# A third buffer for the weights of the modulation, in columns of x that are no longer read, and x loaded one piece a tile

## The chip, the cores and the metric

The kernel runs on all 8 cores of one Trainium2 chip. Each core works on its own part of the input; no core waits for another. The metric is the device time of the slowest core in microseconds, over one execution. Engines are called TensorE (PE in the rows), VectorE (DVE), ScalarE (ACT), GpSimd (POOL) and SyncE (SP).

## The reference

Two layers of a decoder. Each does, for rows `x` of width 1024 and a conditioning vector `c`:

```
mod = silu(c) @ w_ada + b_ada                 # six vectors of 1024: shift, scale, gate, twice
h = rmsnorm(x) * (1 + sc_a) + sh_a
q, k, v, zu, zv = split(h @ w_in)
a_out = attention(q, k, v)                    # window of 128, sinks, qk-norm, rotary
s_out = gelu(zu) * (causal 128x128 product of layernorm(gelu(zv)))
x = x + g_a * (concat(a_out, s_out) @ w_out)
h = rmsnorm(x) * (1 + sc_f) + sh_f
x = x + g_f * (conv-gated FFN of h, width 2816)
```

w_ada is 1024 x 6144 for each layer. The kernel cuts both layers' w_ada into 48 chunks of 256 columns (24 a layer); each chunk is 1 MB in HBM and 512 KB as bf16 in SBUF. A core has 2560 rows of x: 2432 of one sequence (with a lead-in that belongs to the other half of it) and 128 of 16 short sequences.

## The kernel before, in words

**Tiles and blocks.** x is kept transposed in SBUF for the whole kernel (`XT`, 128 partitions x 8 x 2560 f32). Attention goes over tiles of 256 columns, each two blocks of 128. Layer 0 has tiles of columns 0 to 255, 256 to 511 and so on; its first block (columns 0 to 127) only gives keys and values to the next one and is never changed. Layer 1 starts at column 128, and the FFNs at 255 and 384. So columns 0 to 127 are read for the last time when tile 0 of layer 0 has been squared and scaled.

**Order.** `layer_flow` writes one list of steps for each layer, and each engine walks it and does its own part of each step. A tile's step `sq` squares it (ScalarE, L797), `nrm` sums the squares by matmuls with ones, `xr` scales it (VectorE, L1011), `h` modulates it (L812). These steps for tile i+2 lie in the blocks of tile i. `wo` is the output projection (L694), `xh` is the layer norm that GpSimd applies (L1355, L1357).

**w_ada.** Chunks 0 to 7 are loaded at the start into buffers of their own. From chunk 8 on, two buffers take turns. A step `ada` multiplies one chunk (TensorE, 32 matmuls of 17 columns, `ps_pv<-sb_scT,sb_OV`). Layer 0 has two such steps in each block (chunks 8 to 35), layer 1 one (36 to 47). At the same step GpSimd waits until TensorE is through with chunk X and then issues the load of chunk X+2 (L1264). In every second block of a tile GpSimd's step comes behind its `xh` work for the next tile.

**x.** x is loaded in ten pieces of 256 columns. The first three are issued by GpSimd in the opening; the other seven by SyncE, all at once, when the third has landed (L1421 to L1423). Behind them SyncE issues the f32 identity matrix.

**Queues.** Loads with a cast (w_ada, w_in, w_out) are issued by GpSimd, whose queue also holds the masks and the first pieces of x; a later load starts behind the earlier ones. SyncE's queue is separate; both use the same 16 DMA engines.

Of the kernel before, what the change touches and what calls it, by code (L numbers as in the profile page):

```python
# [7 lines left out]
BF16 = mybir.dt.bfloat16  # L8
# [74 lines left out]
NPRE = 8  # L83
NUP = 2
NLATE = 36


def layer_flow(l):
# [175 lines left out]
def build_nc(values):  # L264
    nc = bass.Bass("TRN2", target_bir_lowering=False)
    I = {n: nc.dram_tensor(n, s, F32, kind="ExternalInput").ap() for n, s in IN_SPECS}
# [4 lines left out]
    def sig(name):  # L271
        sigs[name] = Sig(nc, st, name, values)
        return sigs[name]

    with st:
# [3 lines left out]
        XT = sb("XT", [128, 8, NT])  # L279
# [50 lines left out]
        ca = Carver()  # L330
# [33 lines left out]
        qkb = ca.take([640], BF16)  # L364
        obf = ca.take([512], BF16)
        at_ada = ca.raw(4096 + 4224)
        WAp = [ca.view(at_ada + 4096 * i, [8, 256], BF16) for i in range(2)]
        kc = ca.view(at_ada, [16, 128], BF16)
        vcS = ca.view(at_ada + 4096, [16, 2, 66], BF16)
        WsT = ca.take([2, 4, 128], BF16)  # L370
# [47 lines left out]
        MODP = PS[4][:, 260:396]  # L418
# [2 lines left out]
        X_IN = [sig("x_in%d" % i) for i in range(10)]  # L421
        CT_IN, C_IN, MSK_IN, IDB_IN, IDF_IN = sig("c_in"), sig("consts_in"), sig("masks_in"), sig("identity_in"), sig("identity_f32_in")
        WAF_IN = [sig("w_ada_first_in%d" % i) for i in range(NPRE)]
        WAP_IN = [sig("w_ada_in%d" % i) for i in range(2)]
        WINZ_IN, WINU_IN, WINQ_IN = sig("w_in_zv_in"), sig("w_in_u_in"), sig("w_in_qkv_in")
        WOUT_IN, TAB_IN, WST_IN, BRW_IN, BST_IN = (sig(n) for n in ("w_out_in", "tables_in", "wst_in", "brow_in", "bstage_in"))
        KTC_IN, VC_IN, CC_IN = sig("cache_k_in"), sig("cache_v_in"), sig("cache_conv_in")
# [6 lines left out]
        PE_MOD, DVE_MOD = sig("pe_mod"), sig("dve_mod")  # L434
# [54 lines left out]
        def _(e):  # L489
# [8 lines left out]
            def ada_pair(out, w):  # L498
                for c in range(2):
                    ins = group(out[:, c * 17:c * 17 + 17], [(w[:, k, c * 128:c * 128 + 128], scT[:, k, :]) for k in range(8)])  # L500
                return ins
# [39 lines left out]
            def attention(l):  # L541
                tiles, blks, opening, steps = plans[l]
                for kind, X, arg in steps:
# [7 lines left out]
                            ins = e.matmul(bank_of(kind, X, arg)[0:8, g * 128:g * 128 + 128], z8[:, 8 * g:8 * g + 8], WsT[:, arg, g, :], start=True, stop=True)  # L551
                        ins.then_inc(*PE_BIAS.up((l, arg)))
                    elif kind == "ada":
                        e.wait_ge(*WAP_IN[X % 2].at(X))
                        if not arg.kv_only and arg.fi > 0:
                            e.wait_ge(*ACT_MIX.at(arg.n - 1))
                        if X % 4 == 0 and X > NPRE:
                            e.wait_ge(*DVE_MOD.at(X // 4 - 1))
                        ada_pair(MODP[:, 34 * (X % 4):34 * (X % 4) + 34], WAp[X % 2]).then_inc(*PE_MOD.up(X))
                    elif kind == "zv":  # L560
                        B, T = X, X.T
                        if B is tiles[0].full[0]:
# [13 lines left out]
                    elif kind == "qkv":  # L576
                        B, T = X, X.T
                        h_ready(T)
                        i = blks.index(B)
# [674 lines left out]
        def _(e):  # L1254
# [6 lines left out]
                e.dma_start(out=WQ[:, 4 * half:4 * half + 4, :], in_=src[:, 4 * half:4 * half + 4, :]).then_inc(*WINQ_IN.up(l if half else (l, "first"), 16))  # L1261

            def load_ada(j):
                e.dma_start(out=WAp[j % 2][:, :, :], in_=I["w_ada"][j * 128:(j + 1) * 128, :].rearrange("p (k c) -> p k c", k=8)).then_inc(*WAP_IN[j % 2].up(j, 16))  # L1264

            def load_up(l, p, f):

# [30 lines left out]
            def attention(l):  # L1298
                tiles, blks, opening, steps = plans[l]
                if l == 0:  # L1300
                    e.wait_ge(*PE_MOD.at(NPRE - 1))
                else:
                    e.wait_ge(*OUT_CV.at(0))
                    e.wait_ge(*PE_DOWN.at(((0, 2), 15)))
# [4 lines left out]
                    e.memset(vr[i][:, :, 64:65], 1.0).then_inc(*POOL_ONES.up((l, "v") if i == NV - 1 else (l, "v", i)))  # L1309
                e.dma_start(out=brow[0:8, :], in_=I["brow"][:, l * 128:(l + 1) * 128]).then_inc(*BRW_IN.up(l, 16))  # L1310
                if l == 1:
                    for j in range(NLATE, NLATE + 2):
                        load_ada(j)
                e.dma_start(out=WOUT[:, :, :], in_=I["w_out"][l * 128:(l + 1) * 128, :].rearrange("p (k c) -> p k c", k=8)).then_inc(*WOUT_IN.up(l, 16))
                e.wait_ge(*TAB_IN.at(l))
                last = blks[-1]
                for kind, X, arg in steps:
                    if kind == "ada":
                        if X + 2 < (NLATE if l == 0 else 48):
                            e.wait_ge(*PE_MOD.at(X))  # L1320
                            load_ada(X + 2)
                    elif kind == "u" and X is tiles[-1] and arg == 1:
                        e.wait_ge(*PE_QKV.at(tiles[-2].blks[-1].n))
                        e.wait_ge(*PE_U.at((X.n, 1)))
# [74 lines left out]
        def _(e):  # L1399
            def load_x(i):  # L1400
                src = I["xT"].rearrange("p (k n) -> p k n", k=8)
                e.dma_start(out=XT[:, :, 256 * i:256 * i + 256], in_=src[:, :, 256 * i:256 * i + 256]).then_inc(*X_IN[i].up(0, 16))
# [11 lines left out]
            def attention(l):  # L1414
                tiles, blks, opening, steps = plans[l]
                if l == 0:
                    e.wait_ge(*WINZ_IN.at(0))
                    tables(0)
                    e.wait_ge(*PE_MOD.at(NPRE - 1))
                    spatial(0)  # L1420
                    e.wait_ge(*X_IN[2].at(0))  # L1421
                    for i in range(3, 10):
                        load_x(i)  # L1423
                    e.dma_start(out=idf[:], in_=I["ident"][:, :]).then_inc(*IDF_IN.up(0, 16))
                else:
                    e.wait_ge(*PE_DOWN.at(((0, 2), 15)))
                    spatial(1)
                for kind, X, arg in steps:
                    if kind == "rope" and X.out:
                        kdst, vdst = (O["ks"], O["vs"]) if X.samp else (O["kp"], O["vp"])  # L1430
                        e.wait_ge(*DVE_VF.at(X.n))
                        e.dma_start(out=vdst[l * 128:(l + 1) * 128, :], in_=vf32).then_inc(*OUT_V.up(X.n, 16))
                        e.wait_ge(*POOL_ROPE.at((X.n, "hi")))
                        e.dma_start(out=kdst[l * 128:(l + 1) * 128, :], in_=qkn[:, 512:640]).then_inc(*OUT_K.up(X.n, 16))
                    elif kind == "xh" and X.samp:
                        e.wait_ge(*POOL_GVS.at((l, "b")))
                        e.dma_start(out=O["gvs"][l * 128:(l + 1) * 128, :], in_=gz[X.fi % 2]).then_inc(*OUT_GV.up(l, 16))

                e.wait_ge(*OUT_K.at(blks[-1].n))
                e.wait_ge(*OUT_V.at(blks[-1].n))  # L1440
                e.wait_ge(*OUT_GV.at(l))
# [167 lines left out]
```

## Time and profile before

| | |
|---|---|
| time, median of 3 runs | 1724.87 us (1722.27 to 1725.92) |
| profiled execution | 1724.87 us, of which the span of the slowest core (core 2) 1723.3 us |
| spans of the eight cores | 1709.1 to 1723.3 us |
| TensorE busy, core 2 | 1574.1 us, 91% of the span |
| VectorE, ScalarE, GpSimd busy | 65%, 57%, 41% |
| chain that ended last | TensorE 75%, DMA 8%, VectorE 5%, ScalarE 5%, issue 4%, GpSimd 3% |

Layer 0's attention takes the first 380 us or so, its FFN goes to some 930 us; layer 1 follows in the same way, with its attention to about 1200 us. A row of the timeline gives start and duration in us, engine, line, operation, output and inputs, the count of merged instructions, and in brackets how long the engine sat idle before it and what released it. TensorE runs at 1.2 or 2.4 GHz; PEclk on the page is the granted share, 1.0 for 2.4 GHz.

### The profile page before, as it was taken

The numbers are of one execution on the slowest core, as the hardware profiler recorded it, in microseconds if no ns is written. First come the engines' busy times: TensorE is split into PE (matmuls) and PEld (weight loads), VectorE is DVE, ScalarE is ACT, GpSimd is POOL, SyncE is SP. The second block draws the span as 40 slices with busy tenths as digits, with TensorE's granted clock in tenths as the row PEclk, the third lists the DMA queues.
The fourth block names the chain that finished last, engine by engine and source line by source line (L and its number), as shares of the span: only waits on it lengthen the run. The fifth ranks groups of instructions, "written<-read, shape, count | busy, mean of one in ns | idle before, by whom it ended". The sixth has DMA issues, their size and how long they took to land.

```text
span 1723.3 us, 32714 instructions; the slowest of 8 cores (1709.1 to 1723.3 us)
## 1 busy us (share of the span) xinstructions
PE 1574.1 (91%) x11518; PEld 997.4 (58%) x11572; DVE 1117.6 (65%) x2227; ACT 988.1 (57%) x1794; POOL 702.6 (41%) x957
## 2 busy tenths in 40 slices
PE   1478899989999999999998899998899999999998
PEld 1255566655555555555555566665566666656665
DVE  0155566759983799458933566774997389748962
ACT  2366676656672566347725777765666266627750
POOL 3155656634440345025411666663344045404430
PEclk9989999989999999999999999998999999999999
DMA  9994442336754475528495222223586487639736
GB/s 165 204 235 76 74 75 50 35 65 103 135 100 85 80 124 101 101 48 138 75 177 96 43 38 39 37 27 73 93 142 108 79 165 130 113 68 171 132 63 134
DMA packets 58909, 172.23 MB, mean 100 GB/s; under 512 B 12992, under 2 KB 22592, under 8 KB 57728
## 3 DMA queue, kind: packets, MB, share of 16 engines
q0 software_dynamic: 44016, 146.26, 50.5%
q1 hardware_dynamic: 14736, 23.89, 4.8%
q8 instruction: 98, 1.61, 0.4%
q14 instruction: 59, 0.48, 0.1%
HBM read 301.47 MB, written 11.49 MB: 182 GB/s over the span
## 4 chain that ended last, share of the span: by engine, by line
PE 75%; DMA 8%; DVE 5%; ACT 5%; issue 4%; POOL 3%; another core or an unknown queue 0%; DVEq 0%; ACTq 0%; POOLq 0%; SPq 0%
PE ps_qkv L493 19%; PE ps_ring L493 18%; PE ps_pv L752 17%; PE ps_scores L493 13%; DMA sb_OV<-w_ada 4%; PE ps_ring L694 3%; DMA sb_OV<-w_in_u 3%; DMA sb_OV<-w_ffn_out 1%; ACT sb_OV L856 1%; DVE sb_OV L1163 1%; POOL sb_OV L1355 1%; ACT sb_OV L923 1%; PE ps_pv L493 1%; PE ps_scores L629 1%; POOL sb_OV L1337 1%
## 5 line engine op out<-in xcount | busy, mean ns | idle before, releaser
L1374 POOL TENSOR_TENSOR sb_OV<-sb_OV 128x368 bf16<-128x368 f32 (+2 forms) x264 | 260.3, 987 | 517.2 <-ACT sb_OV L886 428.7
L493 PE MATMUL ps_ring<-sb_OV 128*128 128x370 bf16 (+5 forms) x2294 | 370.3, 316 | 19.5 <-DMA sb_OV<-w_in_u 8.2
L493 PE MATMUL ps_qkv<-sb_OV 128*128 128x370 bf16 (+4 forms) x2012 | 361.5, 334 | 18.1 <-DVE sb_OV L1100 6.8
L752 PE MATMUL ps_pv<-sb_OV 128*128 128x368 bf16 (+2 forms) x2112 | 344.0, 325 | 10.3 <-DVE sb_XT L1209 7.3
L493 PEld LDWEIGHTS ps_ring<-sb_OV 128*128 128x128 bf16 x2312 | 222.4, 98 | 152.5 <-issue 25.7
L493 PEld LDWEIGHTS ps_qkv<-sb_OV 128*128 128x128 bf16 x2048 | 202.8, 100 | 158.2 <-issue 35.5
L752 PEld LDWEIGHTS ps_pv<-sb_OV 128*128 128x128 bf16 x2112 | 206.7, 98 | 144.9 <-issue 14.0
L493 PE MATMUL ps_scores<-sb_OV 128*128 128x370 bf16 (+2 forms) x1408 | 241.5, 324 | 0.0
L493 PEld LDWEIGHTS ps_scores<-sb_OV 128*128 128x128 bf16 x1408 | 137.3, 98 | 89.5
L881 ACT ACTIVATE sb_OV<-ps_qkv,sb_small 128x368 f32<-128x368 f32 (+2 forms) x180 | 119.6, 666 | 102.7 <-PE ps_qkv L493 102.7
L881 ACT ACTIVATE sb_OV<-ps_ring,sb_small 128x368 f32<-128x368 f32 (+2 forms) x172 | 114.1, 666 | 102.4 <-PE ps_ring L493 102.4
L1209 DVE SCALAR_TENSOR_TENSOR sb_XT<-ps_pv,sb_MOD,sb_XT 128x368 f32<-128x368 f32 (+2 forms) x80 | 48.6, 611 | 184.6 <-PE ps_pv L752 184.6
L694 PE MATMUL ps_ring<-sb_OV 128*128 128x256 bf16 (+1 forms) x1280 | 148.7, 270 | 6.6 <-DVE sb_XT L1132 4.8
L881 ACT ACTIVATE sb_OV<-ps_scores,sb_small 128x368 f32<-128x368 f32 (+2 forms) x176 | 116.5, 665 | 60.1 <-PE ps_scores L493 55.1
L694 PEld LDWEIGHTS ps_ring<-sb_OV 128*128 128x128 bf16 x1280 | 113.9, 100 | 34.9 <-issue 23.2
L886 ACT ACTIVATE sb_OV<-sb_OV 128x368 f32<-128x368 f32 (+2 forms) x264 | 133.9, 510 | 0.1
L1337 POOL TENSOR_TENSOR sb_OV<-sb_OV 128x640 f32<-128x640 f32 (+1 forms) x39 | 64.0, 1640 | 147.1 <-DVE sb_OV L1100 147.1
L1182 DVE SCALAR_TENSOR_TENSOR sb_OV<-ps_qkv,sb_small,sb_OV 128x368 f32<-128x368 f32 (+2 forms) x180 | 109.7, 610 | 10.4 <-ACT sb_OV L881 7.3
L1184 DVE SCALAR_TENSOR_TENSOR sb_OV<-ps_qkv,sb_small,sb_OV 128x368 f32<-128x368 f32 (+2 forms) x180 | 110.2, 612 | 6.4
L812 ACT ACTIVATE sb_OV<-sb_OV,sb_MOD 128x256 bf16<-128x256 f32 (+1 forms) x152 | 80.7, 588 | 58.6 <-DVE sb_OV L1011 36.0
L1182 DVE SCALAR_TENSOR_TENSOR sb_OV<-ps_scores,sb_small,sb_OV 128x368 f32<-128x368 f32 (+2 forms) x176 | 107.3, 610 | 9.2 <-ACT sb_OV L881 6.0
L1182 DVE SCALAR_TENSOR_TENSOR sb_OV<-ps_ring,sb_small,sb_OV 128x368 f32<-128x368 f32 (+2 forms) x172 | 104.9, 610 | 12.1 <-ACT sb_OV L881 9.1
(141 smaller groups left out, 1876.8 us busy)
## 6 DMA issues: line engine op xcount, KB each, us to landing
sb_OV<-w_ffn_in POOLq DMA_DIRECT2D x132, 512.0 KB, 6.4
sb_OV<-w_ffn_out POOLq DMA_DIRECT2D x48, 704.0 KB, 8.6
sb_OV<-w_ada POOLq DMA_DIRECT2D x48, 512.0 KB, 8.4
sb_XT<-xT SPq DMA_DIRECT2D x7, 1024.0 KB, 21.4
yT<-sb_XT SPq DMA_DIRECT2D x2, 2944.0 KB, 14.1
sb_OV<-w_out POOLq DMA_DIRECT2D x2, 2048.0 KB, 38.7
sb_XT<-xT POOLq DMA_DIRECT2D x3, 1024.0 KB, 38.9
sb_OV<-w_in_q POOLq DMA_DIRECT2D x4, 768.0 KB, 37.4
```

The lines of the kernel that those rows point to most:

```text
L493: ins = e.matmul(out, a, b, start=i == 0, stop=i == len(pairs) - 1)
L629: ins = e.matmul(S[:, kv, :], keys[r, 4, :], q[r, 0:4, :], start=True, stop=True)
L694: ins = e.matmul(bank_of(kind, X, arg)[:, c * N:c * N + N], WOUT[:, k, f0:f0 + 128], mixT[T.par][:, k, T.lo:T.W], start=k == 0, stop=k == 7)
L752: ins = e.matmul(PS[4 + u % 2][:, 0:B.OW], WD[n % NWD][:, f, :], actT[:, f, o:o + B.OW], start=f == 0, stop=f == NF - 1)
L812: ins = e.activation(hA[T.par][:, k, 0:T.pw], tmp[j % 2][:, c, 0:T.pw], AF.Identity, bias=MOD[T.l][:, k, 0:1], scale=MOD[T.l][:, 8 + k, 0:1])
L881: e.activation(conv[half][A.turn(v) % NCV][:, 0:B.OW], ps[:, 2:B.N], AF.Identity, bias=conv_bT[:, l, j:j + 1], scale=conv_wT[:, l, 2, j:j ...
L886: e.activation(cg, cg, AF.Silu)._wait_ge(*DVE_CONV.at((A.n, w, 0, 0))).then_inc(*ACT_SILU.up((A.n, w)))
L1182: e.scalar_tensor_tensor(dst, ps[:, 1:B.N - 1], conv_wT[:, A.l, 1, j:j + 1], dst, ALU.mult, ALU.add)._wait_ge(*ACT_CONV.at((A.n, v, half)) ...
L1184: e.scalar_tensor_tensor(dst, ps[:, 0:B.N - 2], conv_wT[:, A.l, 0, j:j + 1], dst, ALU.mult, ALU.add)._wait_ge(*DVE_CONV.at((A.n, v, half, ...
L1209: e.scalar_tensor_tensor(xs, yb[:, 0:B.W], MOD[l][:, 40 + m, 0:1], xs, ALU.mult, ALU.add)._wait_ge(*PE_DOWN.at((A.n, u))).then_inc(*DVE_FX ...
L1337: e.tensor_tensor(qkn[:, c0:640], qkn[:, c0:640], gqk[:, c0:640], ALU.mult)._wait_ge(*DVE_QN.at(B.n)).then_inc(*POOL_ROPE.up((B.n, "g")))
L1374: e.tensor_tensor(actT[:, f, o:o + B.OW], conv[0][i][:, 0:B.OW], conv[1][i][:, 0:B.OW], ALU.mult)._wait_ge(*ACT_SILU.at((A.n, v))).then_in ...
```

## The change

A third buffer for w_ada is laid over columns 0 to 127 of `XT`, seen as bf16: eight rows of 256 values for each partition, 512 bytes each, which are not adjacent. Chunk j uses buffer (j + 1) mod 3, so chunks 10, 13, 16 and so on lie in the third. Its first load, chunk 10, is issued by GpSimd ahead of the attention's steps and waits until tile 0 is squared and scaled. From then on each `ada` step loads chunk X+3. In layer 1 three chunks are loaded ahead of w_out, not two.

The pieces 4 to 9 of x are issued each when ScalarE has squared the tile before. Piece 3 is issued as before. The opening (chunks 0 to 9, the first three pieces of x, the projections' weights) stays as it is.

```diff
+NSLOT = 3
-        WAp = [ca.view(at_ada + 4096 * i, [8, 256], BF16) for i in range(2)]
+        WAp = [ca.view(at_ada + 4096 * i, [8, 256], BF16) for i in range(2)] + [XT[:, :, 0:128].bitcast(BF16)]
...
-                        e.wait_ge(*WAP_IN[X % 2].at(X))
+                        e.wait_ge(*WAP_IN[(X + 1) % NSLOT].at(X))
...
                 if l == 0:
                     e.wait_ge(*PE_MOD.at(NPRE - 1))
+                    e.wait_ge(*ACT_SQ.at(tiles[0].n))
+                    e.wait_ge(*DVE_XR.at((tiles[0].n, 3)))
+                    load_ada(NPRE + 2)
...
-                    for j in range(NLATE, NLATE + 2):
+                    for j in range(NLATE, NLATE + NSLOT):
                         load_ada(j)
...
                     if kind == "ada":
-                        if X + 2 < (NLATE if l == 0 else 48):
+                        if X + NSLOT < (NLATE if l == 0 else 48):
                             e.wait_ge(*PE_MOD.at(X))
-                            load_ada(X + 2)
+                            load_ada(X + NSLOT)
...
                     e.wait_ge(*X_IN[2].at(0))
-                    for i in range(3, 10):
+                    load_x(3)
+                    for i in range(4, 10):
+                        e.wait_ge(*ACT_SQ.at(tiles[i - 1].n))
                         load_x(i)
```

GpSimd's instructions between the opening's last loads and its first rotary work (`brow` is a small table, L1337 the first rotary instruction), before:

```order
L1264 DMA sb_OV<-w_ada 128x2048 x2
L1305 MEMSET sb_OV 128x32 [waits pe_mod]
L1307 MEMSET sb_OV 128x4 [waits pool_ones]
L1309 MEMSET sb_OV 128x2 x5
L1310 DMA sb_OV<-brow 8x128
L1314 DMA sb_OV<-w_out 128x8192
L1337 TENSOR_TENSOR sb_OV<-sb_OV 128x128 [waits tables_in,dve_qn]
```

and in the changed kernel, whose lines are numbered a little higher:

```order
L1265 DMA sb_OV<-w_ada 128x2048 x2
L1265 DMA sb_XT<-w_ada 128x8x256 [waits pe_mod,act_sq,dve_xr]
L1309 MEMSET sb_OV 128x32
L1311 MEMSET sb_OV 128x4 [waits pool_ones]
L1313 MEMSET sb_OV 128x2 x5
L1314 DMA sb_OV<-brow 8x128
L1318 DMA sb_OV<-w_out 128x8192
L1341 TENSOR_TENSOR sb_OV<-sb_OV 128x128 [waits tables_in,dve_qn]
```

A load into `XT` has come ahead of the memsets, of brow and of w_out, and its waits for ScalarE's squares and VectorE's scaling stand ahead of all of them.

TensorE's two `ada` steps of the third block with the matmuls around them (ps_pv<-sb_scT are the chunks; w_ada_in0, 1 and 2 are the buffers' semaphores), before:

```order
L694 MATMUL ps_ring<-sb_OV 128x128 x15
L493 MATMUL ps_pv<-sb_scT,sb_OV 128x17 [waits w_ada_in0,act_mix,dve_mod]
L493 MATMUL ps_pv<-sb_scT,sb_OV 128x17 x15
L493 MATMUL ps_pv<-sb_scT,sb_OV 128x17 [waits w_ada_in1,act_mix]
L493 MATMUL ps_pv<-sb_scT,sb_OV 128x17 x15
L493 MATMUL ps_qkv<-sb_OV 128x512 [waits act_h_a,dve_qn,act_v]
```

and in the changed kernel:

```order
L695 MATMUL ps_ring<-sb_OV 128x128 x15
L494 MATMUL ps_pv<-sb_scT,sb_OV 128x17 [waits w_ada_in1,act_mix,dve_mod]
L494 MATMUL ps_pv<-sb_scT,sb_OV 128x17 x15
L494 MATMUL ps_pv<-sb_scT,sb_XT 128x17 [waits w_ada_in2,act_mix]
L494 MATMUL ps_pv<-sb_scT,sb_XT 128x17 x15
L494 MATMUL ps_qkv<-sb_OV 128x512 [waits act_h_a,dve_qn,act_v]
```

The instructions are the same and in the same order; the second chunk of this block is read from `XT`.

SyncE's instructions around the pieces of x (L1402), before:

```order
L1410 DMA sb_OV<-wsT 128x512 [waits pe_mod]
L1411 DMA sb_OV<-wbd 128x512
L1412 DMA sb_OV<-bs 8x1024
L1402 DMA sb_XT<-xT 128x8x256 [waits x_in2]
L1402 DMA sb_XT<-xT 128x8x256 x6
L1424 DMA sb_idf<-ident 128x128
```

and in the changed kernel:

```order
L1414 DMA sb_OV<-wsT 128x512 [waits pe_mod]
L1415 DMA sb_OV<-wbd 128x512
L1416 DMA sb_OV<-bs 8x1024
L1406 DMA sb_XT<-xT 128x8x256 [waits x_in2]
L1406 DMA sb_XT<-xT 128x8x256 [waits act_sq] x6
L1430 DMA sb_idf<-ident 128x128
```

Six pieces have each got a wait for ScalarE's squares, and the identity matrix stands behind the last of them.

## Rows read from the trace of the kernel before

**Rows 1.** Waits of TensorE, core 2, 0 to 420 us: total, times, longest.

```profile
PE ps_pv L493 <- DMA sb_OV<-w_ada: 17.9, 10, 2.7
```

**Rows 2.** Timeline of TensorE, core 2: start, duration, in brackets idle time before.

```profile
102.66 0.58 PE L493 MATMUL ps_pv<-sb_scT,sb_OV 128*128 128x17 bf16 x16 [2.69 <-DMA sb_OV<-w_ada]
...
211.93 0.55 PE L493 MATMUL ps_pv<-sb_scT,sb_OV 128*128 128x17 bf16 x16 [2.65 <-DMA sb_OV<-w_ada]
...
239.53 0.55 PE L493 MATMUL ps_pv<-sb_scT,sb_OV 128*128 128x17 bf16 x16
241.81 0.55 PE L493 MATMUL ps_pv<-sb_scT,sb_OV 128*128 128x17 bf16 x16 [1.74 <-DMA sb_OV<-w_ada]
```

**Rows 3.** The chain of waits, core 2, in order of time: start, length, what.

```profile
88.32 14.20 DMA sb_OV<-w_ada
...
122.69 13.24 DMA sb_OV<-w_ada
...
233.18 8.39 DMA sb_OV<-w_ada
```

**Rows 4.** SyncE's queue, timeline, and the line of its pieces of x.

```profile
72.77 48.65 SPq L1402 DMA_DIRECT2D sb_XT<-xT  x7
...
DMA to landing us min/median/max: 16.8/21.4/43.0
```

**Rows 5.** Waits of TensorE, 108 to 300 us, on cores 0, 2 and 7 in turn.

```profile
PE ps_pv L493 <- DMA sb_OV<-w_ada: 6.3, 5, 2.3
...
PE ps_pv L493 <- DMA sb_OV<-w_ada: 12.1, 7, 2.6
...
PE ps_pv L493 <- DMA sb_OV<-w_ada: 11.7, 7, 3.0
```

**Rows 6.** Timeline of TensorE, core 2, layer 1: chunks of two successive long blocks.

```profile
1081.90 0.55 PE L493 MATMUL ps_pv<-sb_scT,sb_OV 128*128 128x17 bf16 x16
...
1108.87 0.55 PE L493 MATMUL ps_pv<-sb_scT,sb_OV 128*128 128x17 bf16 x16
```

**Rows 7.** Timeline of TensorE, qkv matmuls: core 2 three times, core 7, core 0.

```profile
136.98 4.90 PE L493 MATMUL ps_qkv<-sb_OV 128*128 128x512 bf16 x15 [0.23 <-issue]
...
151.25 2.54 PE L493 MATMUL ps_qkv<-sb_OV 128*128 128x512 bf16 x15
...
272.67 3.92 PE L493 MATMUL ps_qkv<-sb_OV 128*128 128x512 bf16 x15 [0.23 <-issue]
...
182.35 4.43 PE L493 MATMUL ps_qkv<-sb_OV 128*128 128x512 bf16 x16
...
121.09 5.28 PE L493 MATMUL ps_qkv<-sb_OV 128*128 128x512 bf16 x16
```

**Rows 8.** Core 2: timeline of VectorE, the line of w_out's loads, timeline of TensorE.

```profile
39.71 0.69 DVE L1011 TENSOR_TENSOR sb_OV<-sb_XT,sb_OV 128x512 f32<-128x512 f32 x1 [0.29 <-ACT sb_OV L812]
...
L1314 POOL DMA_DIRECT2D sb_OV<-w_out x2: 528/543/558, 38.2 to 934.8; - x2
...
DMA to landing us min/median/max: 20.3/38.7/57.1
...
113.18 1.89 PE L694 MATMUL ps_ring<-sb_OV 128*128 128x128 bf16 x16
```

**Rows 9.** DMA issues, core 2: count, KB each, us to landing; x within 0:2.5.

```profile
sb_OV<-vc POOLq DMA_DIRECT2D x2, 512.0 KB, 7.9
...
sb_XT<-xT POOLq DMA_DIRECT2D x1, 1024.0 KB, 8.0
```

**Rows 10.** Timeline of ScalarE, core 2: the squares of a tile in layer 0.

```profile
238.63 1.90 ACT L797 ACTIVATE sb_OV<-sb_XT 128x2048 bf16<-128x2048 f32 x1
```

**Rows 11.** Spans and granted clock of the cores.

```profile
core 0: 1718.2 us, clock 0.980
...
core 2: 1723.3 us, clock 0.980
...
core 7: 1723.2 us, clock 0.981
```

More of the change, by code:

```diff
@@ L423, in build_nc @@
         WAF_IN = [sig("w_ada_first_in%d" % i) for i in range(NPRE)]
-        WAP_IN = [sig("w_ada_in%d" % i) for i in range(2)]
+        WAP_IN = [sig("w_ada_in%d" % i) for i in range(NSLOT)]
         WINZ_IN, WINU_IN, WINQ_IN = sig("w_in_zv_in"), sig("w_in_u_in"), sig("w_in_qkv_in")
@@ L558, in attention @@
                             e.wait_ge(*DVE_MOD.at(X // 4 - 1))
-                        ada_pair(MODP[:, 34 * (X % 4):34 * (X % 4) + 34], WAp[X % 2]).then_inc(*PE_MOD.up(X))
+                        ada_pair(MODP[:, 34 * (X % 4):34 * (X % 4) + 34], WAp[(X + 1) % NSLOT]).then_inc(*PE_MOD.up(X))
                     elif kind == "zv":
@@ L1263, in load_ada @@
             def load_ada(j):
-                e.dma_start(out=WAp[j % 2][:, :, :], in_=I["w_ada"][j * 128:(j + 1) * 128, :].rearrange("p (k c) -> p k c", k=8)).then_inc(*WAP_IN[j % 2].up(j, 16))
+                e.dma_start(out=WAp[(j + 1) % NSLOT][:, :, :], in_=I["w_ada"][j * 128:(j + 1) * 128, :].rearrange("p (k c) -> p k c", k=8)).then_inc(*WAP_IN[(j + 1) % NSLOT].up(j, 16))
             def load_up(l, p, f):
```

## The prediction

> **What bounds the kernel now.** I read the profile from the coarse views to the fine ones. First the waits of TensorE by releaser, over the first 420 us of the slowest core: transfers of w_ada stand in front of its ps_pv matmuls ten times, 17.9 us in total [rows 1]. Then TensorE's timeline, to see where these ten lie. Two lie in the opening, one in layer 0's second block (102.66), and seven between 108 and 300 us, of which two are shown [rows 2]. From 150 us on the rows between them stand nearly without an idle figure, so this is where time can be had. Last the chain of waits: the stretch ahead of each such wait is a w_ada load that took 14.20, 13.24 and 8.39 us from its issue to TensorE's step [rows 3]. The first two fell into the time in which the SyncE queue was moving seven pieces of x, 72.77 to 121.46 us [rows 4]; the third had the queues to itself and was late all the same.
>
> Why is it late when nothing disturbs it? GpSimd issues the two loads only when it has finished the layer norm of the next tile's first block (L1355, L1357), and TensorE wants them in the block after. The pair issued by 233.18 is used at 239.53, where the first chunk is already there, and at 241.81, where TensorE has waited 1.74 us for the second [rows 2]. In the block between, the loads are issued early and nothing waits. So there is one late block in each tile.
>
> **The seven waits after 108 us.** With three buffers the load issued at step X is X+3, not X+2. In a late block the first chunk has then been there for a block, and the second is the *first* of the two loads that GpSimd issued last, not the second. It lands where the first one lands now: before 239.53 in the tile shown, while TensorE gets to the second chunk 0.55 us after the start of the first, at 240.08. The whole 1.74 us goes. Where the first chunk is waited for as well, what that wait has beyond 0.55 us is left. The totals after 108 us are 6.3 us on core 0, 12.1 on core 2 and 11.7 on core 7 [rows 5]. I choose what is left of them: 0.5 us on core 2, nothing on core 0, 1.6 on core 7, which waits for first chunks most.
>
> What could take their place? Layer 1 runs the same tiles with one chunk a block and no such wait: from a long block's chunk at 1081.90 to the next at 1108.87 is 26.97 us [rows 6]. Layer 0's tile from 211.93 to 241.81 is 29.88 us [rows 2]. Two more chunks of 0.55 us bring layer 1's to 28.1; layer 0's without its 1.74 us wait is 28.1. The other engines have kept up with that pace in layer 1, so I let no new wait take the place.
>
> **The clock.** An idle spell is followed by matmuls at 1.2 GHz, not 2.4. The fifteen qkv matmuls at 136.98, behind two w_ada waits, took 4.90 us, and at full clock, at 151.25, 2.54; behind the last of the waits, at 272.67, they took 3.92. On core 7 sixteen took 4.43 us against 2.54 x 16/15 = 2.71, twice in that size, and once 5.28; on core 0 once 5.28 [rows 7]. So the clock gives back 2.36 + 1.38 + about 0.4 in the small matmuls beside them = 4.1 us on core 2, 5.28 - 2.71 = 2.6 on core 0, and 2.6 + 2 x 1.7 = 6.0 on core 7. A drop on core 0 that has no w_ada wait ahead of it I leave standing. The Trainium skill (TensorE: Matmul & The Clock Gate, What's actually happening) has it that the throttled state is the default and activity releases it; the rows at both speeds agree, and by the same rule every idle spell that remains can still lose the clock, so the whole of it would be the most that comes back.
>
> **The three waits before 108 us.** I expect them to stay. They are 17.9 - 12.1 = 5.8 us on core 2. Chunks 8 and 9 are issued as before, behind all the opening's loads. Chunk 11, waited for at 102.66, was on its way from 88.32 [rows 3] and stood behind w_out. Now chunk 10 goes ahead of w_out and chunk 11 behind, the same bytes in another order, and the piece of x that runs beside them is still issued at once. So 11 lands where it did: 0.3 us gained, from the next pieces of x that no longer follow, with bounds of 2.69 us gained (the whole wait) and 0.6 lost.
>
> **What is added at the head.** GpSimd now waits for tile 0's last scaling by VectorE, which starts at 39.71 and takes 0.69 us. Behind it stand the memsets, brow and w_out. w_out was issued at 38.2 and took 57.1 us, so it landed at 95.3; with chunk 10 ahead (about half of the 8 us that two loads took) it lands near 99. Its first use is at 113.18 [rows 8]. Cost nothing; the cover is 14 us, and beyond it each us costs one. In layer 1 one more load goes ahead of w_out, in the same way and with the same cover to within some us.
>
> **The third buffer itself.** Its rows are eight runs of 512 bytes, not one of 4096. No row shows such a load. The nearest on one side is a w_ada load now, 8.39 us for the second of two; on the other the vc load of the same size, cut finer (128-byte runs), 7.9 us median, no slower than that. x, cut into eight runs for each partition, lands in 8.0 us with twice the bytes [rows 9]. I take 0.6 us more for each, which only the late chunk 25 would feel: inside my 0.5. The ends are 0 and 3 us. The Trainium skill (DMA: Bandwidth & Descriptors, Why a DMA increments its semaphore by 16 and not by 1) speaks against the buffer: one descriptor moves one contiguous run, so this load has eight times as many. By it the third buffer would be dear in every third chunk; the vc row does not bear that out.
>
> **x's pieces.** Each is now issued when ScalarE has squared the tile before, as at 238.63 + 1.90 = 240.53 [rows 10], just after the late load has landed and ahead of the early ones, which nothing waits for. It is needed a tile later, 28 us. Alone 1 MB took 8.0 us. Cost nothing. The identity matrix is issued behind the last piece, long before its use.
>
> **The sum.** The slowest core decides, so three are worked out from their spans, 1723.3, 1718.2 and 1723.2 [rows 11]. Core 2: 1723.3 - 11.6 - 4.1 - 0.3 = 1707.3. Core 7: 1723.2 - 10.1 - 6.0 - 0.3 = 1706.8. Core 0: 1718.2 - 6.3 - 2.6 - 0.3 = 1709.0. Core 0, third to fifth now, sets the end. The profiled execution took 1724.87 us, 1.6 over its span, and that is also the median of the three runs. So 1709.0 + 1.6 = 1710.6, and I say 1710.5: 14.4 us, 0.83% less. Of the 15 us and more that core 2 gains, some are lost to a core that had less to gain.
>
> **The rivals.**
> - *The clock does not come back* (0.10). Each idle spell that remains may cost it. Core 7 then ends at 1723.2 - 10.1 + 1.6 = 1714.7. For it speaks the drop on core 0 without a w_ada wait; against it that most drops stand right behind these waits.
> - *Half of the waits stay* (0.08), since the third buffer costs its 3 us or the loads come later against TensorE: 1724.9 - 14.4/2 = 1717.7.
> - *The opening gains too* (0.06). If chunk 11 and what follows it are free of x, core 0 gains another 2 to 4 us with the clock behind it: 1707.
> - *Nothing arrives at the end* (0.05): another releaser takes each place, 1724.5. Layer 1's tile speaks against it.
> - *Slower: pieces of x run into the late loads* (0.05). Before, a piece took 16.8 to 43.0 us, median 21.4 [rows 4]. If it is the transfer that is slow and not the queue of seven, a piece issued at 240.5 still runs at the next late load, 22 us after it. That is the point from which it decides. The late load then takes 13.24 us, not 8.39: 4.85 more, less 0.5 to 1 of slack, a wait of 4.1 instead of 1.74 in each of five late blocks, +12 us: 1724.9 + 12 = 1737, with nothing gained before them. Beyond 29 us the piece is late for its own tile as well, some us for each of six tiles. The 8.0 us of a piece alone speaks against it.
>
> **Chances and range.** The forecast has 0.66, with 1705 to 1715 of its own. Two tenths left out: 1702 to 1719. What this kernel can tell from no change is about 0.2%, 3.4 us, so faster means under 1721.4: 0.66 + 0.10 + 0.08 + 0.06, and a little taken off for what I have not seen, 0.88; within, 0.07; slower, 0.05.
>
> **What would show it.** In the changed profile the w_ada waits ahead of ps_pv after 108 us are gone or under 0.6 us each, the three before stay, 5.8 us on core 2; the qkv matmuls at 137 and 272 take 2.5 us; a layer 0 tile takes 28.1 us; the pieces of x land within 10 us; core 0 or a near one is the slowest. A w_ada wait of over 1 us in late blocks would say that the third buffer or x is in the way; idle time of another releaser in its place, that the loads were not the bound; a w_out wait ahead of the first L694, that the head's wait was not covered.

## The result and the profile after

The changed kernel takes 1708.66 us (median of four runs, 1706.46 to 1728.71), the kernel before 1723.57 us beside it (median of four). In the highest run four cores had a lower granted clock, 0.952 to 0.967, and such runs are left out of every ratio and of the medians and mean spans of the experiments, where the changed kernel stands with 1708.13 us. The ratio is 0.9908, 95% interval 0.9889 to 0.9927: 0.9% faster. The forecast was 1710.5 us.

| | before | after |
|---|---|---|
| profiled execution | 1724.87 us | 1708.13 us |
| span, core 2 (slowest in both) | 1723.3 us | 1706.6 us |
| mean of the eight spans | 1717.9 us | 1703.9 us |
| TensorE busy, core 2 | 1574.1 us | 1565.9 us |
| waits for chunk 11, mean of the cores | 2.0 us | 2.7 us |
| waits for w_ada from chunk 12 on, mean | 9.9 us | 0.5 us |
| time at 1.2 GHz, 95 to 320 us, mean | 20.5 us | 9.8 us |
| the same before 95 us, and after 320 us | 17.5 and 42.9 us | 23.5 and 44.4 us |

The last two rows count the stretches with a granted clock of 0.5, which is 1.2 GHz. The same matmuls take up to twice as long in them (sixteen qkv matmuls 5.28 us [rows 7], and 2.76 us at full clock in the rows of core 7 below), so while TensorE is busy each microsecond of them costs up to half a microsecond.

The waits of TensorE on core 2 after, 0 to 420 us (what was waited for, us in total, times, longest), against 17.9 us in ten waits [rows 1]:

```profile
PE ps_pv L494 <- DMA sb_OV<-w_ada: 6.3, 4, 2.7
PE ps_pv L494 <- DMA sb_XT<-w_ada: 1.3, 1, 1.3
```

Where these stand, from TensorE's timeline on core 2, in the same form as [rows 2]:

```profile
80.44 0.58 PE L494 MATMUL ps_pv<-sb_scT,sb_OV 128*128 128x17 bf16 x16 [2.61 <-DMA sb_OV<-w_ada]
...
101.86 0.58 PE L494 MATMUL ps_pv<-sb_scT,sb_OV 128*128 128x17 bf16 x16 [2.72 <-DMA sb_OV<-w_ada]
...
159.18 0.55 PE L494 MATMUL ps_pv<-sb_scT,sb_OV 128*128 128x17 bf16 x16
159.58 0.55 PE L494 MATMUL ps_pv<-sb_scT,sb_XT 128*128 128x17 bf16 x16
...
200.71 0.55 PE L494 MATMUL ps_pv<-sb_scT,sb_XT 128*128 128x17 bf16 x16 [1.26 <-DMA sb_XT<-w_ada]
...
257.28 0.55 PE L494 MATMUL ps_pv<-sb_scT,sb_OV 128*128 128x17 bf16 x16 [0.72 <-DMA sb_OV<-w_ada]
```

A row of x16 is one whole chunk; a chunk is sixteen matmuls, not 32. The reader is to see three things. The early waits are still there, 2.61 for a chunk of the opening and 2.72 for chunk 11, which was 2.69 before [rows 2]. The seven after 108 us have become two, for chunks 25 and 33. And chunk 25, in `XT`, is the one with more left. Nothing took the place of the old waits: from 108 to 300 us the largest of the others on core 2 is 4.4 us for VectorE's L1092 in seven pieces, and the same line (L1091 there) had 4.2 us in seven pieces before.

SyncE's line of the pieces of x (count, ns of one issue, first and last start), and the transfers' times to landing; before, the median was 21.4 us [rows 4]:

```profile
L1406 SPq DMA_DIRECT2D sb_XT<-xT x7: 539/540/694, 71.8 to 257.3; - x7
...
DMA to landing us min/median/max: 7.0/7.9/30.1
```

Only piece 3, issued first and still beside the opening's loads, is slow (30.1). The clock came back where the waits went: core 7's sixteen qkv matmuls, 4.43 us at 182.35 before [rows 7], take on the same core after:

```profile
173.12 2.76 PE L494 MATMUL ps_qkv<-sb_OV 128*128 128x512 bf16 x16
...
200.90 2.76 PE L494 MATMUL ps_qkv<-sb_OV 128*128 128x512 bf16 x16
```

A tile is now 200.90 - 173.12 = 27.8 us there. The same fifteen matmuls that took 4.90 us on core 2 behind two waits [rows 7] take 2.54 there after:

```profile
132.42 2.54 PE L494 MATMUL ps_qkv<-sb_OV 128*128 128x512 bf16 x15
```

The gain as a mean over the cores closes in the stretch on which the change acts: 9.4 us of waits from chunk 12 on and (20.5 - 9.8) / 2 = 5.3 us of clock at most, less 0.7 us for chunk 11, is 14.0 us, and the time from the first matmul of chunk 10 to that of chunk 35 fell from 185.8 to 171.9 us. That the mean span also fell by 14.0 is in part chance: up to chunk 10 the profiled run was 1.5 us shorter than the one before (0.9 of it stood at chunk 7 already, ahead of all that was changed), and behind chunk 35 it was 1.5 us longer.

### The profile page after: what moved, and what is told of

It is laid out like the page before. It is cut to its first block, busy times and chain, and to the rows that moved or that the text cites. A ratio compares the mean times of both kernels' runs of the same rounds, so it can differ in the third digit from the quotient of the medians.

```text
span 1706.6 us, 32720 instructions; the slowest of 8 cores (1699.3 to 1706.6 us)
## 1 busy us (share of the span) xinstructions
PE 1565.9 (92%) x11518; PEld 994.9 (58%) x11572; DVE 1118.7 (66%) x2227; ACT 988.8 (58%) x1794; POOL 709.1 (42%) x957
## 2 busy tenths in 40 slices
DMA packets 70557, 172.23 MB, mean 101 GB/s; under 512 B 12992, under 2 KB 35904, under 8 KB 69376
## 3 DMA queue, kind: packets, MB, share of 16 engines
q0 software_dynamic: 55664, 146.26, 53.1%
## 4 chain that ended last, share of the span: by engine, by line
PE 78%; DMA 6%; DVE 5%; ACT 4%; issue 4%; POOL 2%; another core or an unknown queue 0%; DVEq 0%; ACTq 0%; POOLq 0%; SPq 0%
PE ps_qkv L494 20%; PE ps_ring L494 20%; PE ps_pv L753 18%; PE ps_scores L494 13%; PE ps_ring L695 4%; DMA sb_OV<-w_in_u 3%; DMA sb_OV<-w_ada 1%; DMA sb_OV<-w_ffn_out 1%; ACT sb_OV L857 1%; PE ps_pv L494 1%; PE ps_scores L630 1%; DVE sb_OV L1164 1%; ACT sb_OV L924 1%; ACT sb_OV L933 1%; DVE sb_OV L1092 1%
## 5 line engine op out<-in xcount | busy, mean ns | idle before, releaser
L494 PE MATMUL ps_qkv<-sb_OV 128*128 128x370 bf16 (+4 forms) x2012 | 355.6, 331 | 18.5 <-DVE sb_OV L1101 6.8
L753 PE MATMUL ps_pv<-sb_OV 128*128 128x368 bf16 (+2 forms) x2112 | 344.2, 325 | 12.1 <-DVE sb_XT L1210 7.3
```

The source lines that it names most:

```text
L494: ins = e.matmul(out, a, b, start=i == 0, stop=i == len(pairs) - 1)
L753: ins = e.matmul(PS[4 + u % 2][:, 0:B.OW], WD[n % NWD][:, f, :], actT[:, f, o:o + B.OW], start=f == 0, stop=f == NF - 1)
```

## The experiments

Ten kernels were run, nine of them in rounds beside the kernel before, which took 1726.64, 1724.92 and 1723.60 us in the three sessions (e1 to e4; e5 to e10; e11 and e12). So the ratios are to be compared, not the times of different sessions. "Span" is the mean span of the eight cores against that of the kernel before in the same session, over the runs whose median is shown; it differs by 1 to 2 us from one run of a kernel to the next. For the change it is one profiled run of each. Waits and the time at 1.2 GHz are means over the eight cores of the profiled run.

| kernel | median us | ratio (95%) | span, us | chunk 11 | chunk 12 on | at 1.2 GHz |
|---|---|---|---|---|---|---|
| before | | 1 | | 2.0 | 9.9 | 20.5 |
| the change | 1708.13 | 0.9908 (0.9889 to 0.9927) | -14.0 | 2.7 | 0.5 | 9.8 |
| e1 x one a tile, two buffers | 1718.91 | 0.9956 (0.9938 to 0.9973) | -7.2 | 1.0 | 6.1 | 12.8 |
| e2 third buffer, x at once | 1715.93 | 0.9928 (0.9909 to 0.9947) | -9.8 | 5.7 | 1.2 | 14.5 |
| e3 before, loads ahead of the norm | 1715.92 | 0.9923 (0.9903 to 0.9943) | -9.4 | 1.6 | 3.2 | 17.1 |
| e4 change, other chunks in `XT` | 1715.99 | one run | -10.0 | 6.2 | 1.3 | 13.7 |
| e5 change, w_out in halves | 1706.90 | 0.9896 (0.9876 to 0.9917) | -15.6 | 0.0 | 0.8 | 6.4 |
| e7 change, loads ahead of the norm | 1708.80 | 0.9906 (0.9888 to 0.9925) | -12.1 | 2.9 | 0.0 | 9.3 |
| e8 two buffers, loads ahead of the norm, x paced | 1709.17 | 0.9907 (0.9887 to 0.9928) | -13.2 | 0.8 | 0.2 | 6.4 |
| e10 change, piece 3 after chunk 11 | 1705.13 | 0.9881 (0.9859 to 0.9903) | -15.8 | 0.0 | 1.5 | 9.0 |
| e11 e7 and e10 together | 1703.90 | 0.9886 (0.9870 to 0.9903) | -15.1 | 0.0 | 0.1 | 4.7 |
| e12 e8 with piece 3 after chunk 11 | 1709.23 | 0.9913 (0.9897 to 0.9928) | -13.2 | 0.0 | 2.1 | 9.6 |

e4's column for chunk 11 holds chunks 10 and 11. After 320 us these kernels have 40.7 to 45.4 us at 1.2 GHz, which is up to 2.4 us of time that none of the edits is known to touch, and single cores differ more (36.8 to 51.9 us in the change). So the columns of waits tell what an edit did, and a difference of 1 or 2 us between two medians does not.

**The two halves of the change apart.** First x alone (e1), then the third buffer alone (e2):

```diff
-                    for i in range(3, 10):
+                    load_x(3)
+                    for i in range(4, 10):
+                        e.wait_ge(*ACT_SQ.at(tiles[i - 1].n))
                         load_x(i)
```

> Two buffers as before, only the pieces 4 to 9 of x are issued one a tile. Theory (late loads bound by GpSimd's order; x only adds to those before 150 us): the w_ada waits between 150 and 300 us stay as they were, 8.7 us on core 2, about 1.7 in each tile; of the 3.4 us around 133 to 137 about 1.7 are left, since the load that took 13.2 us takes some 8.4; the wait at 116 to 120 that some cores had is gone. Gain 2 to 6 us with the clock, time near 1720. Rival (contention with x was the cause of all): gain near the full 15 us, the late waits gone as well. Rival (pieces of x in the way of the late loads): slower, waits over 4 us in late blocks.

```diff
-                    load_x(3)
-                    for i in range(4, 10):
-                        e.wait_ge(*ACT_SQ.at(tiles[i - 1].n))
+                    for i in range(3, 10):
                         load_x(i)
```

> The third buffer as in the change, but the seven pieces of x issued at once as before. Theory: all late waits after 150 us go as in the changed kernel; before 150 us the second chunk comes with the first of two loads, so with x beside it about 0.5 us of wait is left at 133, and a wait of 1 to 2 us at 116 to 120 on the cores that had one. Gain 11 to 15 us, time near 1711, at most 4 us above the changed kernel. Rival (pacing of x does half of the work): time near 1717.

Each gives part: 0.44% and 0.72% by the ratios, 7.6 and 12.4 us, where both together give 0.92%, 15.9 us. So they seem to overlap, though the intervals are wide. For e1 that is a little more than the 2 to 6 us expected; for e2 it lies within the 11 to 15, but its 5.7 us at chunk 11 was in no expectation. What they leave differs. TensorE's timeline of e1 on core 2, one late chunk in each tile:

```profile
171.68 0.55 PE L493 MATMUL ps_pv<-sb_scT,sb_OV 128*128 128x17 bf16 x16 [0.87 <-DMA sb_OV<-w_ada]
201.51 0.55 PE L493 MATMUL ps_pv<-sb_scT,sb_OV 128*128 128x17 bf16 x16 [1.90 <-DMA sb_OV<-w_ada]
...
259.54 0.55 PE L493 MATMUL ps_pv<-sb_scT,sb_OV 128*128 128x17 bf16 x16 [1.43 <-DMA sb_OV<-w_ada]
```

and of e2 on core 2, chunk 11 with seven pieces of x beside it:

```profile
107.46 0.58 PE L494 MATMUL ps_pv<-sb_scT,sb_OV 128*128 128x17 bf16 x16 [5.21 <-DMA sb_OV<-w_ada]
```

So pacing x takes most of the excess of the first tiles away (chunks 12 to 17: 3.6 to 1.1 us as a mean over the cores) and leaves most of the late block of each tile (chunks 20 to 35: 6.4 to 5.0 us); the buffer removes the late blocks and by itself makes chunk 11 worse, on every core (5.0 to 6.5 us against 2.0 before, as a mean). The pacing in the change pays mostly for that.

**Is it the third buffer or the late issue?** The prediction said that the loads are late because GpSimd issues them behind its layer norm. e3 is the kernel before, with the two loads moved ahead of the norm from the third tile on:

```diff
-                for kind, X, arg in steps:
+                mine = [s for s in steps if s[0] in ("ada", "xh", "u", "kv", "rope")]
+                for i in range(1, len(mine)):
+                    if mine[i][0] == "ada" and mine[i - 1][0] == "xh" and mine[i - 1][1] is mine[i - 1][1].T.full[0] and mine[i - 1][1].T.idx > 1:
+                        k = i
+                        while mine[k][0] == "ada":
+                            k += 1
+                        mine[i - 1:k] = mine[i:k] + [mine[i - 1]]
+                for kind, X, arg in mine:
```

> Two buffers, x at once, no buffer in x: only GpSimd's order differs. In the blocks with the layer norm of the next tile's first block, the two loads are issued ahead of that norm, not behind it. Theory (the loads are late by GpSimd's 4.5 us of norm, not by bandwidth or by the count of buffers): the loads are issued at 228 in place of 232.6, the late waits after 150 us go, 8.7 us on core 2, and those at 133 to 137 shrink to 0 to 1 us. Gain 10 to 16 us, time near 1711, as good as the third buffer. GpSimd's norm comes 1 to 1.5 us later, which nothing waits for. Rival (the third buffer is needed since a load has to be a block ahead): gain under 5 us.

After 138 us no core waits for w_ada any more, with two buffers. TensorE, core 2 of e3; the `x32` rows are two chunks with no idle time between them:

```profile
136.22 0.58 PE L493 MATMUL ps_pv<-sb_scT,sb_OV 128*128 128x17 bf16 x16 [2.09 <-DMA sb_OV<-w_ada]
150.22 0.96 PE L493 MATMUL ps_pv<-sb_scT,sb_OV 128*128 128x17 bf16 x32
...
178.00 0.96 PE L493 MATMUL ps_pv<-sb_scT,sb_OV 128*128 128x17 bf16 x32
...
205.78 0.96 PE L493 MATMUL ps_pv<-sb_scT,sb_OV 128*128 128x17 bf16 x32
```

With e3 alone the kernel gains 0.77%, as much as with the third buffer alone (0.72%). The late issue was the cause of the late blocks. The waits that are left, up to 138 us, lie in the time of the seven pieces of x. Then e8 adds the pacing of e1 to e3, still with two buffers:

> No third buffer: two buffers, x issued one piece a tile, GpSimd's two loads ahead of the layer norm in late blocks. Theory (a late load needs 4.5 us, from the order or from a buffer, not both; and chunk 11 waits 1.7 us less without the cut load ahead of w_out): no w_ada waits after 108 us, chunk 11's wait near 1.0 us on the mean, time 0 to 3 us under the changed kernel's, ratio 0.989 to 0.991. Rival (the third buffer gives more than the order): ratio 0.993 or more, waits of 1 us left in late blocks.

It has the ratio of the change, 0.9907 against 0.9908 (its profiled run, 1705.1 us, was its fastest). And e7 puts e3's order on top of the change:

> The changed kernel with GpSimd's two loads ahead of the layer norm in late blocks. Theory: the last waits after 108 us (0 to 2.0 us by core) go, nothing else moves: 0 to 2 us faster than the changed kernel, ratio 0.990. Rival (what the cores still wait for is the cut buffer's own time): the waits stay at 1.3.

No wait for chunks 12 and later is left, on any core, and the time does not move (0.9906): the 0.5 us it could give is less than these rounds tell. With x paced and piece 3 in its old place, the third buffer and the order are two ways to the same 0.9%.

**Does the wait follow the cut buffer?** In e4 chunks 8 to 11 use the two plain buffers and `XT` holds chunks 12, 15, 18, 21 and so on; so chunk 21 is a cut one in a late block, and chunk 25 is plain.

```diff
+def slot(j):
+    return j - NPRE if j < NPRE + 2 else (j - NPRE - 2) % NSLOT
...
-                    load_ada(NPRE + 2)
+                    load_ada(NPRE + 4)
...
-                        if X + NSLOT < (NLATE if l == 0 else 48):
+                        step = 2 if X < NPRE + 2 else NSLOT
+                        if X + step < (NLATE if l == 0 else 48):
```

> The changed kernel with another turn of the buffers: chunks 12, 15, 18, 21, ... 33 lie in the columns of x in place of 10, 13, 16, ... 34. So the late chunks 21 and 33 are in the cut buffer and 25 is not. Theory (a load into the cut buffer takes 0.5 to 0.6 us longer, and that decides where the last waits stand): on core 2 the wait at 200 us falls from 1.26 to about 0.7, the one at 257 rises from 0.72 to about 1.3, and one of 0.3 to 0.6 may come at 171. Chunk 12's load stands ahead of w_out and 10 behind it, so a wait for chunk 10 of up to 3 us may come at 99. Rival (the place in the program decides, not the buffer): 1.26 stays at 200 and 0.72 at 257.

TensorE, core 6 of e4:

```profile
104.88 0.58 PE L498 MATMUL ps_pv<-sb_scT,sb_OV 128*128 128x17 bf16 x16 [3.22 <-DMA sb_OV<-w_ada]
107.30 0.58 PE L498 MATMUL ps_pv<-sb_scT,sb_OV 128*128 128x17 bf16 x16 [1.84 <-DMA sb_OV<-w_ada]
...
177.37 0.55 PE L498 MATMUL ps_pv<-sb_scT,sb_OV 128*128 128x17 bf16 x16
179.96 0.55 PE L498 MATMUL ps_pv<-sb_scT,sb_XT 128*128 128x17 bf16 x16 [2.03 <-DMA sb_XT<-w_ada]
```

Chunks 10 and 11 both stand behind w_out now, and wait more (chunk 10 by 3.2 to 5.4 us, where up to 3 was expected). The late wait has moved to chunk 21, on six of the eight cores, where in the change chunk 25 had it on three; chunk 25 is free of it on all cores but core 4, which also waits 1.55 us for the plain chunk 29. The same wait at the other cut late chunk, 33, did not appear; that part of the expectation missed. So the cut buffer makes a wait likelier, not certain, and by one run of e4 that is no more than a strong hint. In the change's own chain of waits the late loads of chunks 25 and 33 read (start, us):

```profile
192.29 8.17 DMA sb_XT<-w_ada
...
249.41 7.62 DMA sb_OV<-w_ada
```

0.55 us longer in `XT`, where the prediction had taken 0.6. Both of these were slowed by something else. The loads that run alone show the cost by itself, in the DMA view of core 2 after, 960 to 1080 us (KB each, median us to landing):

```profile
sb_OV<-w_ada POOLq DMA_DIRECT2D x6, 512.0 KB, 5.1
sb_XT<-w_ada POOLq DMA_DIRECT2D x3, 512.0 KB, 5.8
```

Over all cores these medians are 5.14 and 5.74 us, so the cut buffer costs 0.6 us a load. Chunk 25's load, at 8.17, was 2.4 us over that, and what slowed it is not known.

**What holds chunk 11?** Two loads stand in its way: w_out ahead of it in the same queue, and piece 3 of x beside it in the other. e5 puts the second half of w_out behind chunks 11 and 12:

```diff
-                e.dma_start(out=WOUT[:, :, :], ...)
+                load_wout(0)
+                if l == 1:
+                    load_wout(1)
...
+                        if X == NPRE + 1:
+                            load_wout(1)
```

> The changed kernel; w_out is loaded in two halves, the first where it stands, the second behind the loads of chunks 11 and 12. Theory (chunk 11 waits for what is ahead of it in GpSimd's queue): 2 MB of reading less is ahead of it, some 6 us, so the wait for chunk 11, 0.6 to 3.8 us on the eight cores, goes; the second half lands near 108, at the time of its first use, and may cost up to 1 us there. With the clock that follows, 3 to 5 us faster than the changed kernel: ratio to the kernel before 0.988. Rival (the place is set by ScalarE's exp and the clock, not by the load): the wait goes but the matmuls behind it stay at half clock, gain 1 to 2 us. Rival on the other side: the second half is late for the first L695, slower than the changed kernel.

The wait goes on every core, 2.7 to 0.0, and the mean of the spans falls from 1703.9 to 1699.1 us in the profiled runs. The ratio alone does not show a gain over the change (0.9896 against 0.9908, within both intervals), since it goes by the slowest core: in the profiled run core 5 alone stayed at 1707.0 us, with the others at 1694.8 to 1703.6, and core 5 had 53.1 us at 1.2 GHz after 320 us, where the others had 36.9 to 44.5. The mean span shows it: 15.6 us under the kernel before, where e7, which stands for the change among the kernels run beside e5, is 12.1 under it. e10 moves the other one:

```diff
                     e.wait_ge(*X_IN[2].at(0))
+                    e.wait_ge(*PE_MOD.at(NPRE + 3))
                     load_x(3)
```

> The changed kernel; piece 3 of x is issued only when chunk 11 has been multiplied, near 100 us, not at 72. Theory (chunk 10's load in 1024 packets of 512 bytes takes turns with piece 3's packets, and w_out and chunk 11 pay for it): piece 3 takes 1024 x 63 ns / 16 = 4.0 us of the engines between 76 and 100, so chunk 11 lands 3 to 4 us sooner, its wait goes on all cores, and the matmuls behind it may keep the clock: 3 to 5 us faster than the changed kernel, ratio 0.988. The piece lands near 110, needed at 115. Rival (piece 3 is not in the way; chunk 11 waits for w_out alone): wait stays 2 to 3 us, ratio 0.991. If the piece is late for its tile, slower by the lateness once.

It goes as well, and the mean span is 15.8 us under the kernel before. Chunks 12 and later wait a little more, 1.5 us as a mean, most of it for chunk 25 on five cores. TensorE, core 2 of e10, chunks 10 and 11, against 101.86 with 2.72 after:

```profile
97.15 0.60 PE L494 MATMUL ps_pv<-sb_scT,sb_XT 128*128 128x17 bf16 x16
97.60 0.58 PE L494 MATMUL ps_pv<-sb_scT,sb_OV 128*128 128x17 bf16 x16
```

How piece 3 does it is seen in the DMA view of 76 to 86 us on core 2 (q0 is GpSimd's queue, q1 SyncE's: packets, MB, share). The kernel before:

```profile
q0 software_dynamic: 208, 1.68, 101.6%
q1 hardware_dynamic: 125, 0.13, 6.8%
```

the changed kernel:

```profile
q0 software_dynamic: 1013, 1.22, 79.5%
q1 hardware_dynamic: 856, 0.87, 35.2%
```

and e10:

```profile
q0 software_dynamic: 1107, 1.74, 114.8%
```

Before, GpSimd's queue moved w_out in packets of 16 KB there, and SyncE's piece of x got about one 1 KB packet for each. Now chunk 10 is there, in 512-byte packets, and x again gets about one for each, but one of 1 KB for one of 512 bytes is two thirds of the bytes: x moves 0.87 MB instead of 0.13, and GpSimd's queue 1.22 instead of 1.68. From the packets' records the last packet of w_out ends at 94.8 us as a mean over the cores before, at 98.9 in the changed kernel and at 94.9 in e10. That is 4.1 us, and the two loads behind it start so much later. The Trainium skill (DMA: Bandwidth & Descriptors, Queues, rings and completion order) says that a DMA engine takes turns between its queues at packet boundaries; the counts here agree, with the packet as the trace records it (834 packets beside 794 in 8 us, in the last section).

**The order and piece 3 together.** e11 is the change with e7's order and e10's piece 3:

> The changed kernel with both edits that helped by themselves: GpSimd issues its two loads of w_ada ahead of the layer norm in the late blocks, and piece 3 of x is issued after TensorE is through with chunk 11. If the two gains are of different waits (late loads: 0.5 us as a mean over the cores, chunk 11: 2.7), the wait of chunk 11 falls from the 2.9 us it has with the order alone to 0.3 to 1, no late wait is left, and the time is 1703 to 1705, no more than 2 us under the version with piece 3 alone. If moving loads ahead of the norm costs GpSimd's next work as much as it gives, the time is that of piece 3 alone, 1705 to 1707.

1703.90 us, 0.9886 (0.9870 to 0.9903): 20 us under the kernel before, in the same session. Its interval overlaps that of the change, so by the ratios alone it is not shown to be the faster of the two; the mean span, 15.1 us under the kernel before, speaks for it. Late waits are 0.1 us, chunk 11 is not waited for, and the time at 1.2 GHz in this stretch is the least of all, 4.7 us. All eight spans lie within 5.1 us (1697.2 to 1702.3), those of the change within 7.3. Whether the order adds to e10 can't be told: the ratios are 0.9886 and 0.9881. e12 is the same without the third buffer:

> The kernel before, with two buffers of w_ada only, GpSimd's loads ahead of the layer norm in the late blocks, pieces 4 to 9 of x issued one a tile and piece 3 after chunk 11. If the third buffer gives nothing that order and pacing don't give, this is within 2 us of the same version with a third buffer (1703 to 1707), and its wait for chunk 11 is under 0.5 us, since w_out is ahead of neither more nor less than before. If the third buffer is worth something once chunk 11's rival is gone, it is 1708 or more, with waits of 0.5 to 1 us left in the late blocks.

Of the two outcomes named, the second came in its time, with its waits at another place: 1709.23 us, 5.3 us slower than e11 in the same session (the intervals of the ratios, 0.9897 to 0.9928 and 0.9870 to 0.9903, touch). Chunk 11 is in time, the late blocks are clean, but piece 3 now runs beside the loads of chunks 12 and 13. TensorE, core 0 of e12:

```profile
110.98 0.58 PE L493 MATMUL ps_pv<-sb_scT,sb_OV 128*128 128x17 bf16 x16 [1.77 <-DMA sb_OV<-w_ada]
113.85 0.58 PE L493 MATMUL ps_pv<-sb_scT,sb_OV 128*128 128x17 bf16 x16 [2.29 <-DMA sb_OV<-w_ada]
```

and the same place and core of e11, where three chunks are under way:

```profile
109.64 0.55 PE L494 MATMUL ps_pv<-sb_scT,sb_OV 128*128 128x17 bf16 x16
111.00 0.55 PE L494 MATMUL ps_pv<-sb_scT,sb_XT 128*128 128x17 bf16 x16 [0.81 <-DMA sb_XT<-w_ada]
```

So the third buffer seems to be worth something once piece 3 is out of chunk 11's way, 2 to 5 us, though order alone replaces it in the late blocks. How much of the 5.3 us these waits make is only roughly known: the late waits are 2.0 us longer as a mean, and 4.9 us more at 1.2 GHz cost up to 2.4, but the mean spans of the two profiled runs lie only 2.3 us apart (1702.1 and 1699.8), the slowest cores 5.8 (1708.1 and 1702.3), and over the runs of the table the mean spans 1.9. So the gain of 2 us is likely, and how much more there is stays open.

## Why the prediction was right, and where it was not

- *Seven waits after 108 us go.* Right, by its mechanism: e3 and e8 show that the late issue was the cause. Left were 2.0 us on core 2 (0.5 forecast), nothing on core 0 (nothing) and nothing on core 7 (1.6). On core 2 chunk 25 was late by 1.26 us, of which the term for the cut load covers 0.6, and chunk 33 by 0.72; neither the rest nor chunk 33 had a term. A wait over 1 us in a late block was a sign that the prediction had set against itself (the third buffer or x in the way); by e7, where the order takes all of these waits away and the time stays, it cost nothing that can be measured. That no other releaser takes the place was right, and the tile came to 27.8 us where 28.1 was worked out.
- *The clock.* Right in kind, too small in size. Between 95 and 320 us core 0 went from 20.5 to 6.8 us at 1.2 GHz, worth up to 6.9 us where 2.6 were counted; core 2 from 23.9 to 13.7, worth 5.1 against 4.1; core 7 from 23.9 to 10.2, worth 6.9 against 6.0. The mis-sized term is the one of core 0. One drop of 6.8 us, behind the wait for chunk 13, was counted; gone besides are two of 3.4 us, at 113 and 147 us, with no w_ada wait ahead of them, of which the prediction had left one standing. From about 118 to 320 us no core of the changed kernel drops at all, though core 2 still waits 1.26 us there. What had caused these two drops on core 0 stays open.
- *The three waits before 108 us.* They stayed, but the step "the same bytes in another order ... 11 lands where it did: 0.3 us gained" missed in its sign. It cost 0.7 us as a mean (2.0 to 2.7), and 2.2 on core 0. Two effects are in that 0.7: the pieces of x that no longer follow gave more than the 0.3 counted (2.0 to 1.0 us in e1), and the new place of chunk 10, which was counted as nothing, took 1.7 (1.0 to 2.7). The bytes were the same; the packets were not. Chunk 10 moved ahead of w_out, in small packets, shares its time with piece 3, and w_out ends 4.1 us later. On core 2 the wait itself is the same, 2.69 and 2.72, and all three waits on core 2 came to 5.6 us where 5.8 was written, which is why that core alone does not show it. The bound of 2.69 us gained is what e10 reached, where the wait is gone.
- *The head.* Nothing waits for w_out, as forecast; it ended at 98.9 where "near 99" was worked out. It was right for the first use of w_out, and it was also the fact from which the miss above could have been read: what stands behind w_out ends later with it.
- *The cut buffer.* 0.6 us a load where it runs alone, 0.6 taken. It is dear only beside another queue.
- *x's pieces.* Right: 7.9 us median, no late piece. The slower rival, x in the way of the late loads, did not come, but the same collision stood where the change had left x at once, at piece 3.
- *The sum.* Core 2 was forecast at 1707.3 us and came to 1706.6, core 7 at 1706.8 and 1704.1, core 0 at 1709.0 and 1705.2. So in the profiled run core 2 sets the end, 2.4 us under what core 0 was given; in the other runs it was core 0 once and core 1 once, so which core ends last is in part chance. With 1.5 us outside the span, core 2's 1706.6 is 1708.1, and the median, 1708.66, lies 1.8 below 1710.5. On core 0 two terms missed in opposite ways: the clock gave 4.3 us more than was counted, and chunk 11, with 2.2 us lost where 0.3 gained was counted, 2.5 us less. Without both it would have come to 1707.2 us, level with core 2, and the sum to 1707.3 + 1.6 = 1708.9. The 2.0 us that are left are chance, as far as the traces tell: its opening was 4.1 us shorter than before, and what lies behind chunk 35 was 2.1 longer. That the forecast was right is owed to the mechanism of the late blocks and to the clock behind them; that it was so near is in part luck.

## What to carry to other kernels

When a buffer is said to remove a wait, look first at who issues the load and behind what: moving two instructions did for the late blocks the same as a third buffer. When a load changes its place in a queue, count its packets beside those of the other queues at that time, not its bytes, and carry the shift on to all that stands behind it. And work out the slowest core's gain for several cores: of the 16.7 us that core 2 gained, the mean of the cores had 14.0.

## What the runs showed of the hardware

- A load into eight runs of 512 bytes for each partition went as 1024 packets of 512 bytes, not 128 of 4096: the whole execution has 70557 packets against 58909, 896 more for each of 13 such loads. x, with eight runs of 1024 bytes, goes as packets of 1024 bytes.
- The cost of these small packets is small alone (5.74 against 5.14 us from issue to landing, medians of 24 and 48 loads in layer 1) and large beside a second queue, since turns go by packet: 834 packets of 512 bytes beside 794 of 1024 between 76 and 84 us on core 2 after, and before, between 80 and 88 us, 76 packets of 16 KB beside 82 of 1 KB.
- GpSimd takes longer to issue them. The line of the w_ada loads, core 2 after (ns of one, least, median, most):

```profile
L1265 POOL DMA_DIRECT2D sb_OV<-w_ada x27: 536/607/622, 12.3 to 1072.1; - x27
L1265 POOL DMA_DIRECT2D sb_XT<-w_ada x13: 897/977/979, 40.4 to 1060.9; - x13
```

0.37 us more for each, which is over half of the 0.6 us that such a load takes longer.
